# The mask of the prompt's attention scores: added by DVE in place in PSUM instead of multiplied in by PE

**Profiler page.** The page is one execution under the profiler, slowest core; times in us unless marked ns, Lnnn a source line. Parts: engine busy times, 40 slices in busy tenths (PEclk is TensorE's granted clock), DMA queues, the critical chain, the costliest instruction groups (busy, mean ns, idle before and its releaser), DMA issues.

```text
span 3175.1 us, 44440 instructions; the slowest of 8 cores (3138.1 to 3175.1 us)
## 1 busy us (share of the span) xinstructions
PE 2413.1 (76%) x13720; PEld 1201.1 (38%) x13976; DVE 1006.2 (32%) x2086; ACT 1116.1 (35%) x2359; POOL 383.3 (12%) x798
## 2 busy tenths in 40 slices
PE   4779947878979888857777936356877788697997
PEld 1335423434434444433444412123333334344453
DVE  1122211342433434422332213433233333433422
ACT  1112211373473553645254225133231332325220
POOL 1000101111101101122233011010001000100000
PEclk9889978999989999889898977678988899898998
DMA  8984687434525325256556572455559233443442
GB/s 168 201 207 117 196 133 177 148 118 149 176 81 185 130 102 179 91 110 139 122 114 127 150 166 77 102 130 152 158 117 249 101 119 126 145 138 109 147 147 93
DMA packets 102863, 444.10 MB, mean 140 GB/s; under 512 B 20496, under 2 KB 33424, under 8 KB 67568
## 3 DMA queue, kind: packets, MB, share of 16 engines
q1 hardware_dynamic: 66896, 320.74, 30.1%
q0 software_dynamic: 35744, 120.50, 21.2%
HBM read 438.84 MB, written 94.97 MB: 168 GB/s over the span
## 4 chain that ended last, share of the span: by engine, by line
PE 55%; DMA 15%; ACT 9%; issue 8%; DVE 7%; POOL 3%; SPq 1%; DVEq 0%; ACTq 0%; POOLq 0%
PE ps L1194 19%; PE ps L1214 14%; DMA arena<-wscr 5%; PE ps L2254 3%; PE ps L1230 3%; ACT arena L1492 3%; PE ps L2300 2%; DMA arena<-w_gu 2%; DVE arena L1536 2%; DMA wscr<-arena 2%; DMA arena<-w_d 2%; ACT L1492 2%; DMA o_kv<-arena 2%; DVE arena L1634 1%; PE ps L1180 1%
## 5 line engine op out<-in xcount | busy, mean ns | idle before, releaser
L1194 PE MATMUL ps<-arena 128*128 128x512 bf16 x4103 | 997.6, 399 | 100.0 <-DMA arena<-wscr 57.4
L1194 PEld LDWEIGHTS ps<-arena 128*128 128x128 bf16 x4224 | 422.8, 102 | 618.7 <-issue 201.6
L1214 PE MATMUL ps<-arena 128*128 128x512 bf16 x2148 | 493.4, 386 | 23.2 <-DMA arena<-w_d 19.6
L1549 DVE TENSOR_TENSOR arena<-ps,arena 128x512 bf16<-128x512 f32 x264 | 182.5, 691 | 1031.7 <-PE ps L1194 554.5
L1406 ACT ACTIVATE arena<-ps 128x512 f32<-128x512 f32 x264 | 157.5, 597 | 499.5 <-PE ps L1194 495.4
L1214 PEld LDWEIGHTS ps<-arena 128*128 128x128 bf16 x2200 | 214.8, 99 | 282.4 <-issue 44.1
L1536 DVE SCALAR_TENSOR_TENSOR arena<-arena 128x1024 bf16<-128x1024 f32 (+1 forms) x136 | 174.0, 1281 | 213.9 <-POOL arena L1715 213.2
L1393 ACT ACTIVATE arena<-arena 128x1024 bf16<-128x1024 f32 x136 | 142.7, 1051 | 228.5 <-PE ps L1180 59.0
L1492 ACT ACTIVATE arena<-ps,arena 128x256 bf16<-128x256 f32 x384 | 176.9, 473 | 121.9 <-DVE arena L1634 121.2
L1713 POOL TENSOR_SCALAR arena<-arena 128x1 f32<-128x1 f32 x136 | 27.8, 205 | 1307.8 <-ACT arena L1393 1303.8
L1230 PE MATMUL ps<-arena 128*128 128x512 bf16 (+1 forms) x663 | 161.3, 389 | 26.6 <-DMA arena<-wscr 25.5
(11 more groups left out here) (209 smaller groups left out, 2395.9 us busy)
## 6 DMA issues: line engine op xcount, KB each, us to landing
arena<-wscr SPq DMA_DIRECT2D x186, 1024.0 KB, 5.5
wscr<-arena SPq DMA_DIRECT2D x42, 1024.0 KB, 10.3
arena<-w_gu POOLq DMA_DIRECT2D x22, 1024.0 KB, 13.3
arena<-wscr SPq DMA_DIRECT2D x20, 768.0 KB, 4.6
arena<-xo SPq DMA_DIRECT2D x17, 512.0 KB, 11.1
hs<-arena POOLq DMA_DIRECT2D x17, 512.0 KB, 6.3
arena<-hs SPq DMA_DIRECT2D x17, 512.0 KB, 7.5
y<-arena POOLq DMA_DIRECT2D x17, 512.0 KB, 4.4
```

Source lines behind the costliest of these rows:

```text
L1194: ins = e.matmul(self.ps[f.i][:, 0:512], lhsT=wv[:, w, k, col], rhs=self.uT1[:, k, 0:512], start=(k == 0), stop=(k == 7))
L1214: ins = e.matmul(self.ps[f.i][:, :], lhsT=self.hT[:, s.f0 + k, x * 128:(x + 1) * 128], rhs=wv[:, k, :], start=(s.part == 0 and k == 0), st ...
L1549: e.tensor_tensor(out=self.hT[:, s.f, 0:512], in0=self.ps[s.u.i][:, :], in1=t[:, 0:512], op=ALU.mult).then_inc(self.free[s.u.i], 1)
```

**Starting point.**

| what | value |
|---|---|
| time, median of 3 runs (lowest, highest) | 3405.63 us (3157.34, 3429.77) |
| profiled execution, its own time | 3176.69 us |
| its span on the slowest core | 3175.1 us |
| busy PE, weight load, DVE, ACT, POOL | 76%, 38%, 32%, 35%, 12% |
| mean granted TensorE clock, eight cores | 0.888 to 0.896 |
| chain that ended last: PE, DMA, ACT, issue, DVE | 55%, 15%, 9%, 8%, 7% |

**Task.**

```python
def band_attn(q, k, v, steps):
    ...
    sc = jnp.einsum('nbqkgd,nbjkd->nbkgqj', qb, kk, preferred_element_type=jnp.float32) * ATTN_SCALE
    qi = jnp.arange(BLOCK)[:, None]
    kj = jnp.arange(2 * BLOCK)[None, :]
    dist = qi + BLOCK - kj
    band = (dist >= 0) & (dist <= steps)
    has_prev = (jnp.arange(nb) > 0)[:, None, None] | (kj >= BLOCK)[None]
    mask = band[None] & has_prev
    sc = jnp.where(mask[None, :, None, None], sc, -jnp.inf)
    lse = jax.nn.logsumexp(sc, axis=-1)
    p = jnp.exp(sc - lse[..., None]).astype(v.dtype)
    o = jnp.einsum('nbkgqj,nbjkd->nbqkgd', p, vv, preferred_element_type=jnp.float32)
```

**Patch.** The product of the identity with the mask, the first into each score bank, is dropped, and each score product starts its own half of the bank. DVE adds the mask (bf16, in SBUF) to the whole bank in place in PSUM, signals itself through a new semaphore, and then reduces the bank as before. Units of kind C are as they were. In the plan each masked unit gets two counts of the new semaphore.

```diff
+        self.s_ma = sem("mask_added")
...
+        u.ma = [self.pl.nth("ma"), self.pl.nth("ma")] if u.kind not in ("C", "X") else None
...
-        m = self.masks[:, self.unit_mask(u), :]
         for f in u.S:
             e.wait_ge(self.free[f.i], f.before)
-            e.matmul(self.ps[f.i][:, :], lhsT=self.identb, rhs=m, start=True, stop=False)
         for h in range(4):
             f = u.S[h // 2]
             ks, q = self.keys(u, u.hid[h])
-            ins = e.matmul(self.ps[f.i][:, (h % 2) * 256:(h % 2) * 256 + 256].rearrange("p (s t) -> p s t", s=2), lhsT=q, rhs=ks, start=False, stop=(h % 2 == 1))
+            ins = e.matmul(self.ps[f.i][:, (h % 2) * 256:(h % 2) * 256 + 256].rearrange("p (s t) -> p s t", s=2), lhsT=q, rhs=ks, start=True, stop=True)
             if h % 2:
                 ins.then_inc(self.full[f.i], 1)
...
             e.wait_ge(self.full[f.i], f.k)
+            if u.kind != "C":
+                e.wait_ge(self.s_c[1], 16)
+                e.tensor_tensor(out=self.ps[f.i][:, :], in0=self.ps[f.i][:, :], in1=self.masks[:, self.unit_mask(u), :], op=ALU.add).then_inc(self.s_ma, 1)
+                e.wait_ge(self.s_ma, u.ma[i])
             e.tensor_reduce(out=out, in_=self.ps[f.i][:, :].rearrange("p (h k) -> p h k", h=2), axis=AX.X, op=ALU.max, negate=True).then_inc(self.s_mx, 1)
```

**After the run.** New time over old: 1.0116, so slower.

The changed kernel is slower: 3191.68 us median (3187.36 to 3285.41, 4 runs) against 3281.49 us for the kernel before (3149.71 to 3429.77, 4 runs). The medians cannot be set against each other, since in some runs of either kernel one die works at a lower clock and the run is some per cent longer; the ratio of the undisturbed runs is 1.0116, 95% interval 1.0081 to 1.0151. That is about 37 us of 3153.5 us, the mean of the two such runs of before (3157.34 and 3149.71 us).

The account below looks back on a forecast made before the run. PE was taken to bound the down steps, a ring of ACT and DVE the gate and up steps with units. Terms of +24, -10 and +4 us gave +18 us, forecast as 3425 us, range 3165 to 3460 us.

Parts of the forecast that it names:

- forecast +24 us: Gate and up steps, about 40 units: the first addition with its semaphore, 0.75 us, lengthens the turn; taken as 0.6 us each.
- PE's saving is lost: Gate and up steps: the scores have long been there when DVE comes to them, so dropping PE's products gains nothing.
- forecast -10 us: Down steps, where PE is the limit: some 24 units save 0.42 us each.
- forecast +4 us: The 16 units of kind 16, a chain through all three engines: 0.75 us more, some 0.5 us less.
- forecast sum: Whole kernel: gate and up steps, down steps and kind 16 together, +18 us, 0.5% slower.
- within 2%: Whole kernel: time changes by at most 2% either way, chance 0.86.
- forecast time of 3425 us: Whole kernel: predicted time, set against the median of before, 3405.63 us.
- The step by the profiled execution's level, 3195 us: Whole kernel: the sum of +18 us set against before's profiled run of 3176.69 us.
- The strongest way to the other side: Whole kernel: the ring has more slack, PE's 34 us (160 products, 0.21 us each) come off nearly in full, 0.9% faster.

**Why the prediction was half right.**

**What moved the time.** DVE's addition for the first bank of each unit stands ahead of the first row maximum, and that maximum releases ACT. In the gate and up steps ACT and DVE take turns (table load, exponentials, table load, Silu; then product, norm work, maxima), and PE is not in that turn: with the mask left out altogether the turn was as before. The addition lengthened it from 8.84 to 9.64 us and from 8.15 to 8.95 us in the two turns read, to within 0.02 us on all eight cores. Over all gate and up steps with units, measured between the same instructions of ACT, this kernel took 26.8 us more than before. With DVE adding for the first bank alone the turns were the same and these steps took 30.6 us more; with DVE adding for the second bank alone, the same count of additions, the turns stayed at 8.84 and 8.15 us and the kernel took 0.9987 (0.9969 to 1.0004) of before. With PE's product kept as well the kernel took 1.0183 of before, so it was not the lighter PE that made it slower. This is the main cause of the 1.16%, and the prediction had it.

**The gate and up steps: forecast +24 us, measured +26.8.** The step went from one turn (0.75 us for an addition and its semaphore; 0.6 with some turns bound by PE) to 40 units. The two turns grew by 0.80 us, and over 40 units it was 0.67 us each. That "PE's saving is lost" there was nearly right: with the mask left out altogether these steps were 4.4 us shorter, of the 17 us (80 products of 0.21 us) that lie in them.

**The down steps: forecast -10 us, measured -1.3. This is the step that failed.** "24 units lie in down steps: 0.42 us saved each" took the additions to be free for all 24 units because PE is the limit there. For 20 of them that held: up to the transposes ahead of the last unit of each queue this kernel was 6.4 us quicker than before, without any mask it was 7.2 us (20 units of 0.42 us are 8.4 us), and with PE's product and DVE's additions together 0.8 us. But the last of the 6 units in each of the four queues has its scores behind the last down product, and its exponentials stand ahead of the first Silu of the gate and up steps. There both of its additions show: 1.29 us from its transposes to that Silu, four times, 5.1 to 5.2 us on every core, and nothing without the additions. So 5.2 us of the gain were given back where PE is no longer the limit. With DVE adding for these 24 units alone the down steps took 1.5 us more than before and the kernel 1.0008 (0.9993 to 1.0024) of it. The sums up to the transposes differ by several us from core to core, so the 6.4 us are rough; the 5.2 us are not.

**The units of kind 16: forecast +4 us, measured +7.9.** The forecast counted one addition a unit here, 0.75 us, against 0.5 us of PE. Between the same instructions, these units were 6.9 us quicker without any mask (0.43 us each), and the additions on top of that cost 14.8 us (0.93 us each). In these steps no table load stands between the first maximum and the exponentials, so the second addition shows as well. The timeline of the kernel after:

```profile
2008.06 0.69 DVE L1636 TENSOR_TENSOR ps<-ps,arena 128x512 f32<-128x512 f32 x1
2008.23 0.47 ACT L1492 ACTIVATE arena<-ps,arena 128x256 bf16<-128x256 f32 x1 [1.33 <-DVE arena L1638]
...
2008.70 0.46 ACT L1492 ACTIVATE arena<-ps,arena 128x256 bf16<-128x256 f32 x1
2008.85 0.69 DVE L1638 TENSOR_REDUCE arena<-ps 128x2 f32<-128x512 f32 x1
...
2009.63 0.47 ACT L1492 ACTIVATE arena<-ps,arena 128x256 bf16<-128x256 f32 x1 [0.38 <-DVE arena L1638]
...
2014.65 0.47 ACT L1492 ACTIVATE arena<-ps,arena 128x256 bf16<-128x256 f32 x1 [1.82 <-DVE arena L1638]
```

ACT is through with the first two exponentials and waits 0.38 us for the second maximum. The round from one unit's first exponential to the next is 2014.65 - 2008.23 = 6.42 us; in before the round of the same two units was 5.91 us (1987.20 to 1993.11 us).

**The sum and the time.** The forecast sum was +18 us, 0.5 to 0.6%; the three parts above give +33 us and the timing 1.16% (0.81 to 1.51%), twice as much. Of the 15.4 us that were missing, 8.7 lie in the down steps, 3.9 in kind 16 and 2.8 in the gate and up steps. The direction and "within 2%" were right. The forecast time of 3425 us was set against before's median of the first three runs, 3405.63 us, and that was no firm ground: with a fourth run the median of before became 3281.49 us. This kernel's median was 3191.68 us, and three of its four runs lie at 3187 to 3192 us; that the range of 3165 to 3460 us held it is owed to its width. The step by the profiled execution's level, 3195 us, came near in part by luck, since that execution of before was 0.7% above the mean of 3153.5 us, more than the sum forecast.

**The strongest way to the other side**, PE's 34 us coming off nearly in full, had no ground in the runs: even with no mask at all, on PE or on DVE, the kernel was only 0.56% (0.23 to 0.89%) faster.

**What to carry to other kernels.**

Before moving work off the busiest engine, find the ring of engines that sets the pace of each stage, and what stands ahead of the instruction that releases the next engine: 0.8 us ahead of the first maximum cost 0.8 us a turn, and the same work behind it cost nothing there. "That engine is only a third busy" says little about an engine that works through one queue. "The other engine is the limit here" held inside the down steps, but only up to their last unit: count a unit to the stage whose work waits behind it, not to the one whose products stand ahead of it. And a chain of waits that has moved to another engine is not yet lost time; the distance between the same two marks in both kernels tells.

If the mask is to leave PE, its second bank is the half that can move at no measured cost in all, but it gained nothing measurable either. An edit that the runs suggest, DVE adding in the down steps except for the last unit of each queue, was not run; an estimate from the 6.4 to 7.2 us that PE's saving was worth up to that unit is 0.2% at most.

**What the runs showed of the hardware.**

A DVE instruction that waits for the one ahead of it was dearer here than its duration. In the timeline after, the maximum starts 0.79 us behind the addition whose semaphore it waits for (882.94 to 883.73 us; the median of all 1280 such pairs of the eight cores is 0.79 us as well), while the next addition, which waits for nothing of DVE's, starts 0.61 us behind that maximum (884.34 us), at the same 0.69 us of duration each. An addition of the same shape with an independent instruction behind it (line 1549, then line 1536) has 0.61 us too (880.26 to 880.87 us). So the wait cost 0.18 us. The Trainium skill, "VectorE: DVE Perf Modes", section "The DRAIN you can't avoid", reports that eight copies took the same time with a semaphore after each as with one after the last alone, and that the semaphore costs nothing extra there. For an addition and the maximum that waits for it this trace shows otherwise, and the measurement decides.

A table switch on ACT cost 1.29 us here: the table load starts at 878.20 us, 0.02 us behind the end of the instruction ahead of it, and the Silu behind it starts at 879.49 us. The Trainium skill, "ScalarE: Activation LUTs", section "What ACT_TABLE_LOAD costs", gives 1283 ns for the load, with which the trace agrees, and some 1380 ns more for a drain, of which this trace shows nothing. By that page the two switches of a turn would be 5.3 us; by the trace they are 2.6 us.
